# A convolution, LRU and gating layer on eight cores: input rows prepared one tile earlier, convolution groups placed in other slots, zeros multiplied at the start

### What is the reference?

```python
u = _rmsnorm(h, g_norm)                    # x * rsqrt(mean(x^2) + EPS) * g
z = u @ w_in                               # 1024 -> 5 x 1024
a_val, a_glu, a_gate, b_x, b_gate = ...    # the five parts of z
v = a_val * jax.nn.sigmoid(a_glu)
v, new_a = _causal_dwconv(v, buf_a, w_dw_a, b_dw_a)          # 31 taps a channel
v = jax.nn.silu(_layernorm(v, ln_g, ln_b)) * jax.nn.silu(a_gate)
xb, new_b = _causal_dwconv(b_x, buf_b, w_conv_b, b_conv_b)   # 4 taps
# _rglru: r, i = sigmoid(xb @ w_r + b_r), sigmoid(xb @ w_i + b_i), by head
# a = exp(-8 r softplus(-lam));  h_t = a h_(t-1) + sqrt(1 - a^2) (i xb)
yb, h_last = _rglru(xb, h0, w_r, b_r, w_i, b_i, lam)
yb = yb * jax.nn.silu(b_gate)
mix = jnp.concatenate([v, yb], axis=-1) @ w_out
h = h + mix
pe = (p @ w_pe) * jax.nn.sigmoid(h @ w_pg)
y = _rmsnorm(h + pe, g_final)              # and the new states
```

### Which lines change?

- **Input.** Tile t+1 is prepared a tile ahead. ACT takes the squares of blocks 0 to 7 before the first bx copy, 8 to 11 at the end of slot 0, 12 to 15 and the sample rows in slot 1. The scaling of tile 1 is done before slot 0, that of tiles 2 and 3 at the end of slots 0 and 1. PE's transposes of tile u+1 stand in slot u behind each pair of av and ag, DVE's weighting behind each glu.
- **Roots.** The Sqrt on ACT and the reciprocal on DVE, for the input and for the final norm, become two small operations on POOL: times 1/D plus EPS, then a power with exponent -0.5 from a new tile `mhalf`.
- **Zeros.** Before the first transpose PE multiplies a zeroed cv16 into psS[0] 60 times (512 columns each); `stats(0)` later starts that bank anew.
- **Convolution groups.** Slots 4 to 23 take one each, 24 to 29 two each. vI of group i+4 is spread right after group i; the weight casts are put into slots by the tables `CAST_AT` and `PRE_AT`. The shifted sample states are sent in slot 10 (before: 12), the last two fetches after the loop.
- **Slots 28 to 31.** bg stands before the gates on PE, `tanh_bg` before the gate trio on ACT, `bg_silu` before `b_first` on DVE.

```diff
-CONV_AT = [[] if u < 4 or u >= 30 else [2 * (u - 4), 2 * (u - 4) + 1] if u < 8 else [2 * u - 28, 2 * u - 27] if u >= 28 else [u]
-           for u in range(NU)]
+CONV_AT = [[] if u < 4 or u >= 30 else [u - 4] if u < 24 else [2 * u - 28, 2 * u - 27] for u in range(NU)]
+SPREAD_AT = [[] for u in range(NU)]
+for _i in range(NU):
+    _w = max(3, 4 * (_i // 4) - 1)
+    SPREAD_AT[max([_w] + [u for u in range(NU) if _i - 4 in CONV_AT[u]])].append(_i)
...
+            pe.wait_ge(v_const, 2)
+            for k in range(60):
+                pe.matmul(psS[0][:], lhsT=onesb[:], rhs=cv16[:], start=True, stop=True)
...
-                for c, nt in A1_AT[u]:
+                for j, (c, nt) in enumerate(A1_AT[u]):
                     inproj(c, nt, ("av", c, nt), e_av)
                     inproj(8 + c, nt, ("ag", c, nt), e_ag)
+                    if u < 3:
+                        turn_x(4 * u + 4 + 2 * j)
+                        turn_x(4 * u + 5 + 2 * j)
...
-                gates(u)
-                if u in (1, 2):
-                    turn_x(4 * u + 4)
-                    turn_x(4 * u + 5)
+                if u < 28:
+                    gates(u)
                 inproj(32 + u // 4, u % 4, ("bg", u), e_bg)
-                if u == 0:
-                    turn_x(4)
-                    turn_x(5)
+                if u >= 28:
+                    gates(u)
                 if u < 3:
-                    turn_x(4 * u + 6)
-                    turn_x(4 * u + 7)
...
-            for k in range(4):
+            for k in range(8):
                 square_x(k)
-            root_x(0)
             bx_copy(0)
...
-                gate_exp(u)
+                if u < 28:
+                    gate_exp(u)
                 tanh_bg(u)
+                if u >= 28:
+                    gate_exp(u)
                 if u == 0:
-                    for k in range(4, 8):
+                    for k in range(8, 12):
                         square_x(k)
-                    root_x(1)
...
+            def root_x(t):
+
+                for k, n, R in ((4 * t, 4, 128), (16, 1, NS))[:1 + (t == NT - 1)]:
+                    pool.wait_ge(a_sqx, k + n)
+                    pool.tensor_scalar(out=ssq[:R, k:k + n], in0=ssq[:R, k:k + n], scalar1=1.0 / D, scalar2=EPS, op0=ALU.mult,
+                                       op1=ALU.add).then_inc(p_rs, 1)
+                    pool.wait_ge(p_rs, 2 * t + 1 + 2 * (k == 16))
+                    pool.wait_ge(p_zero, 3)
+                    pool.tensor_tensor(out=rstd[:R, k:k + n], in0=ssq[:R, k:k + n], in1=mhalf[:R, 0:1].to_broadcast([R, n]),
+                                       op=ALU.pow).then_inc(p_rs, 1)
```

More of the change, by code:

```diff
@@ L56 @@
         A1_NO[_a] = len(A1_NO)
-CONV_AT = [[] if u < 4 or u >= 30 else [2 * (u - 4), 2 * (u - 4) + 1] if u < 8 else [2 * u - 28, 2 * u - 27] if u >= 28 else [u]
-           for u in range(NU)]
+CONV_AT = [[] if u < 4 or u >= 30 else [u - 4] if u < 24 else [2 * u - 28, 2 * u - 27] for u in range(NU)]
[3 more added lines that the diff above has]
+    SPREAD_AT[max([_w] + [u for u in range(NU) if _i - 4 in CONV_AT[u]])].append(_i)
+CAST_AT = [[] for u in range(NU)]
+for _n in range(RING, 40):
+    _u = slot_done(_n - RING)
+    if 10 <= _n < 37:
+        _u += 1
+        while _u < 31 and (len(CAST_AT[_u]) >= (2 if _u % 4 == 0 or _u >= 28 else 0 if _u % 4 == 3 else 1) or any(CAST_AT[_u + 1:])):
+            _u += 1
+    CAST_AT[_u].append(_n)
+PRE_AT = [[] for u in range(NU)]
+_k = 0
+for _u in range(4, NU):
+    for _i in range(0 if _u % 4 == 3 else 2 if _u % 4 == 1 and _u < 28 else 1):
+        if _k < 26:
+            PRE_AT[_u].append(_k)
+            _k += 1
+assert _k == 26
 A_S = {k: i + 1 for i, k in enumerate(["bx", "gs", "ths", "tri", "as", "a2", "ms", "msq", "std", "a2r", "ls", "gts"])}
@@ L958, in norm_y @@
                 g0 = s - s % 2
[L959 to L961 removed]
+                dve.wait_ge(p_ry, 2 * (s // 2) + 2)
                 dve.wait_ge(d_gfb, 16)
@@ L980, in _ @@
                 uT_scale(k)
+            pre_rows(1)
             for u in range(NU):
@@ L990, in _ @@
                     glu(c, nt)
-                    if u in (1, 2) and j == 0:
-                        pre_rows(u + 1)
+                    if u < 3:
+                        uT_scale(4 * u + 4 + 2 * j)
+                        uT_scale(4 * u + 5 + 2 * j)
+                        if u == 2 and j == 1:
+                            uT_scale_s()
                 if u >= 2:
@@ L1117, in diag_b, with root_y @@
                                    in1=wcb_sb[:, c, :].unsqueeze(2).to_broadcast([128, KB, 128]), op=ALU.mult).then_inc(p_dB, 1)
+            def root_x(t):
[7 more added lines that the diff above has]
+                                       op=ALU.pow).then_inc(p_rs, 1)
+            def root_y(s):
+                R = rows_of(s)
+                g0 = s - s % 2
+                pool.wait_ge(a_sqy, s + 1)
+                pool.tensor_scalar(out=sq2[:R, g0:s + 1], in0=sq2[:R, g0:s + 1], scalar1=1.0 / D, scalar2=EPS, op0=ALU.mult,
+                                   op1=ALU.add).then_inc(p_ry, 1)
+                pool.wait_ge(p_ry, 2 * (s // 2) + 1)
+                pool.tensor_tensor(out=sq2[:R, g0:s + 1], in0=sq2[:R, g0:s + 1], in1=mhalf[:R, 0:1].to_broadcast([R, s + 1 - g0]),
+                                   op=ALU.pow).then_inc(p_ry, 1)
             def pre_rows(t):
-                pool.wait_ge(v_rstd, t + 1 + (t == NT - 1))
+                root_x(t)
+                pool.wait_ge(p_rs, 2 * t + 2)
                 for r in range(2, 4):
@@ L1168, in _ @@
                     load_wri(u // 4 + 2)
-                for n in range(RING, len(PIECES)):
-                    if slot_done(n - RING) == u:
-                        cast(n)
-                if 5 <= u < 31:
-                    pre_cast(u - 5)
+                for n in CAST_AT[u]:
+                    cast(n)
+                for k in PRE_AT[u]:
+                    pre_cast(k)
             pool.wait_ge(v_mixB, NU)
@@ L1198, in _ @@
                                    in1=wdw_sb[:, c, 0:30].unsqueeze(1).to_broadcast([128, NS, 30]), op=ALU.mult).then_inc(p_smp, 1)
+            for s in list(range(1, 16, 2)) + [16]:
+                root_y(s)
         @block.sync
```

90 lines of the change are left out of this document (29 added, 61 removed).

### Where does the old version spend its time?

How to read it: one execution, slowest core, us unless ns; L and a number is a source line. 1 busy time by engine, 2 the same in 40 slices (tenths; PEclk the granted TensorE clock), 3 DMA queues, 4 the chain that set the end, 5 groups by cost and what they waited for, 6 DMA issues and landing times.

```text
span 805.3 us, 11470 instructions; the slowest of 8 cores (795.1 to 805.3 us)
## 1 busy us (share of the span) xinstructions
PE 659.2 (82%) x3340; PEld 298.8 (37%) x3340; DVE 446.3 (55%) x591; ACT 415.5 (52%) x596; POOL 242.0 (30%) x224
## 2 busy tenths in 40 slices
PE   0656749676799997999999866788899999999982
PEld 0222324232344443444444322333344444444431
DVE  0341363555557876677777765755543555454444
ACT  3155453534366756466666536655633445544454
POOL 4423230532343524334353511355525000000000
PEclk9988789888999999999999987999999999999997
DMA  8940002611373784646363646271164232233111
GB/s 173 244 137 0 1 0 70 121 52 37 89 152 62 156 157 106 151 94 156 84 155 77 137 116 175 62 244 55 55 188 144 80 86 71 79 109 105 56 52 57
DMA packets 52284, 83.47 MB, mean 104 GB/s; under 512 B 9760, under 2 KB 31136, under 8 KB 51504
## 3 DMA queue, kind: packets, MB, share of 16 engines
q1 hardware_dynamic: 42176, 62.95, 25.4%
q0 software_dynamic: 10048, 19.78, 16.0%
HBM read 81.10 MB, written 30.24 MB: 138 GB/s over the span
## 4 chain that ended last, share of the span: by engine, by line
PE 50%; DVE 15%; ACT 13%; issue 13%; DMA 7%; POOL 1%; DVEq 1%; ACTq 0%; SPq 0%; POOLq 0%
PE psg L407 18%; PE psg L496 14%; PE psg L519 7%; DVE xb L909 5%; PE psg L471 4%; DMA cscr<-stage 3%; DVE xb L903 2%; PE psg L431 2%; DMA xrow<-x_p 2%; ACT th L647 2%; PE psg L530 2%; ACT L647 2%; ACT bxb L633 2%; DVE mixB L917 1%; ACT asq L682 1%
## 5 line engine op out<-in xcount | busy, mean ns | idle before, releaser
L407 PE MATMUL psg<-uT,ring 128*128 128x512 bf16 x1024 | 253.5, 401 | 16.2 <-DVE uT L853 9.3
L407 PEld LDWEIGHTS psg<-uT,ring 128*128 128x128 bf16 x1024 | 102.7, 102 | 149.4 <-issue 47.5
L1104 POOL TENSOR_TENSOR T<-maskb,w_sb 128x1152 bf16<-128x1152 bf16 x32 | 69.4, 2173 | 108.5 <-PE psg L440 108.5
L1111 POOL TENSOR_TENSOR asq<-aa 128x512 f32<-128x512 f32 x32 | 35.4, 1107 | 132.5 <-ACT aa L671 132.5
L440 PE MATMUL psg<-vI,T 128*128 128x512 bf16 x288 | 69.0, 386 | 6.8 <-DMA vI<-vscr 6.8
L471 PE MATMUL psg<-uT,ring 128*128 128x512 bf16 x256 | 60.5, 386 | 11.9 <-DVE cvN L932 8.7
L519 PE MATMUL psg<-wpg_sb,h1T 128*128 128x512 bf16 (+1 forms) x272 | 61.5, 379 | 3.2 <-ACT h1T L723 3.2
L633 ACT ACTIVATE bxb<-psg 128x512 bf16<-128x512 f32 x32 | 42.3, 1321 | 37.5 <-PE psg L407 37.5
L496 PE MATMUL psg<-wo_sb,mixB 128*128 128x512 bf16 x256 | 60.5, 379 | 0.0
L496 PE MATMUL psg<-wo_sb,cvN 128*128 128x512 bf16 x248 | 58.7, 379 | 0.0
L909 DVE TENSOR_TENSOR_SCAN xb<-aa,hst,xb 128x512 f32<-128x512 f32 x24 | 51.6, 2150 | 5.8 <-DVE xb L903 5.8
(11 more groups left out here) (170 smaller groups left out, 1056.7 us busy)
## 6 DMA issues: line engine op xcount, KB each, us to landing
ring<-w_in POOLq DMA_DIRECT2D x40, 256.0 KB, 10.3
xrow<-x_p SPq DMA_DIRECT2D x16, 512.0 KB, 24.6
cscr<-stage SPq DMA_DIRECT2D x32, 256.0 KB
cvN<-cscr SPq DMA_DIRECT2D x8, 1024.0 KB, 17.5
cvh<-x_p SPq DMA_DIRECT2D x16, 512.0 KB, 4.3
y_p<-cvh SPq DMA_DIRECT2D x16, 512.0 KB, 3.1
vscr<-vch SPq DMA_DIRECT2D x8, 512.0 KB, 2.7
vI<-vscr SPq DMA_DIRECT2D x32, 128.0 KB
```

The costliest lines, as they stand in the source:

```text
L407: i = pe.matmul(ps[:], lhsT=w[:, kc * 128:(kc + 1) * 128], rhs=uT[:, kc, nt * TN:(nt + 1) * TN], start=(kc == 0), stop=(kc == 7))
L1104: pool.tensor_tensor(out=T[i_ % 2][:].rearrange("p a (b c) -> p (a b) c", c=32), in0=maskb[:].unsqueeze(1).to_broadcast([128, 36, 32]), in ...
L1111: pool.tensor_tensor(out=a2[u % 2][:], in0=aa[u % 2][:], in1=aa[u % 2][:], op=ALU.mult).then_inc(p_a2, 1)
```

### How long did it take before?

| | us |
|---|---|
| median of two runs (808.09 to 810.34) | 809.21 |
| the profiled execution, device time | 806.8 |
| its span on the slowest core (core 1) | 805.3 |
| spans of the eight cores | 795.1 to 805.3 |
| PE busy | 659.2 (82%) |
| DVE busy | 446.3 (55%) |
| ACT busy | 415.5 (52%) |
| POOL busy | 242.0 (30%) |

### What did the forecast say?

Slots 0 to 2 were bound by input preparation in a row with their work, 4 to 7 by PE's wait for cvh, 8 to 11 by PE. Terms summed to -30.6 from 806.8, 776.2, forecast 777; range 757 to 792 (0.81).

### What happened to the run time?

Faster: a run takes 3.9% less time than it did.

| | before | after |
|---|---|---|
| median, us | 808.07 (10 runs) | 776.79 (11 runs) |
| ratio, 95% interval | | 0.9614 (0.9593 to 0.9635) |
| profiled execution, us | 806.8 | 775.87 |
| span of its slowest core, us | 805.3 (core 1) | 774.3 (core 3) |

Some executions of every kernel run with the cores of one die or both at a lower granted clock and take longer: the medians of the table are of all runs, while the ratios, and the medians further down, leave such runs out (776.6 for the changed kernel).

The account below looks back on a forecast made before the run.

Parts of the forecast that it names:

- Slots 0 to 2: First slots: preparing the input a tile ahead takes them from 91.25 to 60 us, -31.2; bounds 54 to 72.
- Slots 4 to 7: One convolution group each in place of two: 48.5 us against 83.21, -34.7; bounds 44.5 to 55.
- the cast of bg(4)'s weights is late: Slot 4: this cast lands 10.9 us after conv_b(4), where PE wants it at 6.7, so +4.2.
- Slots 24 to 27: Two groups each now: 83.21 us against 45.29, +37.9, with four waits for cvh; low bound +9.5.
- cheap double slots at the back: Rival, 0.12: the cvh wait belongs to slots 4 to 7, so slots 24 to 27 cost +9.5 to +25; 748 to 764.
- loop through ACT and DVE: Double slots: priced by latencies from conv_a over ACT's stage and DVE's queue to stats, not by PE's work.
- Slots 8 to 23: -7 us: the one wait for vI, 4.6, goes as vI is spread four groups ahead; bounds -8 to -4.
- Slots 28 and 29: Late slots with two groups before and after the change: 0 us.
- Slots 30 and 31: Last slots: gate trio behind Tanh of bg, which waits for mixB, 2.7 later a slot; +5, bounds 0 to +6.
- The tail: Final norm: two POOL operations replace Sqrt, its table load and a reciprocal; -1.5 us, bounds -2 to +6.
- dear power: Rival, 0.04: a power on POOL takes several us a call; from 5.6 us a call the kernel takes 826, slower.
- dear first call: Case, 0.08: POOL's first power takes longer than the others, paid once at tile 0; for 5 us more, +3, 780.

Follow-up runs that it names:

- x_late: Changed kernel with squares, scalings, transposes and weightings of the input put back where they were, roots still on POOL: 808.98 us, ratio 0.9995.
- no_zeros: Changed kernel without the 60 multiplications of zeros: 775.96 us, ratio 0.9607.
- stats_late: Changed kernel with the second pair of statistics matmuls of a double slot behind conv_b of the next slot: 749.70 us, ratio 0.9278.
- groups_front: Changed kernel with the convolution groups back where they were, two each in slots 4 to 7 and 28, 29: 788.62 us, ratio 0.9758.
- groups_front_quiet: Changed kernel with two groups each in slots 4 to 7 and 28, 29, and both sample-state transfers in slot 5 rather than 10: 779.35 us, ratio 0.9646.
- gates_first: Changed kernel with the gates ahead of bg in slots 28 to 31 too, as before the change: 773.33 us, ratio 0.9573.
- tail16: Changed kernel with the root of the last row block alone (16 sample rows) on ACT and DVE: 774.75 us, ratio 0.9580.
- roots_back: Changed kernel with all roots as before, Sqrt on ACT and reciprocal on DVE, input still a tile ahead: 789.03 us, ratio 0.9763.

### Why the prediction held, and where it missed

The sum came within 0.4 us of what was measured, and that is in part luck: the terms are off by -3.3 to +2.0 us, and these errors cancel.

**Slots 0 to 2.** Right in size (-31.7 for -31.2) and cause: x_late shows that the order alone carries it, no_zeros that the zeros add nothing. The single slots were 21.1, 19.3 and 19.1 for 21, 19 and 20. My allowance for the low clock in slots 0 and 1 was needed (0.90 and 0.86).

**Slots 4 to 7.** Right in size; the step "the cast of bg(4)'s weights is late" was only half of it. Slot 4 took 13.97. The cast was issued at 112.79 and landed 4.2 later, at 117.0; but at 117.07 DVE had also just ended the glu whose bank bg needed, and bg began at 117.26:

```profile
117.26 5.30 PE L431 MATMUL psg<-uT,ring 128*128 128x512 bf16 x16 [1.37 <-DVE vch L884]
```

Two waits ended together, 1.4 us, and behind them bg and the next bx took 5.30 us, where such a pair takes 3.62 at the full clock. The slot cost +2.9, where the prediction had 4.2 of waiting for the cast and nothing for the clock. (Its addends give 48.7, not 48.5.)

**Slots 24 to 27.** Right: +39.0 for +37.9, with the four waits forecast. The choice that mattered was to price a double slot by the one row that showed one, and not by PE's work; stats_late shows why that row held, against the rival of cheap double slots at the back: a wait in PE's order, with the lower clock behind it. The loop through ACT and DVE by which the prediction explained the price isn't the price by itself: it is still there in stats_late, where the four slots take 57.77.

**Slots 8 to 23.** Size about right (-5.8 for -7), the reason not enough. "vI is spread four groups ahead" is in groups_front too, and a wait for vI was there, at 9.4 us in slot 12. What takes that one away is distance, four slots between v and its first convolution, or the two state transfers out of the way (180.15). The 4.6 of the kernel before stood in slot 16, four slots behind the same two transfers (slot 12 there); whether they caused that wait too, no run shows.

**Slots 28 and 29.** The step "0: two groups before and after" missed. The kernel before waited 2.2 us for vI there:

```profile
PE psg L440 <- DMA vI<-vscr: 2.2, 1, 2.2
```

That went by the same distance: groups_front_quiet, without it, waits 2.3 again and takes 34.36, 3.6 more than the changed kernel. So the groups' place accounts for all of the 3.3, and 1.3 beyond the wait itself stays open. bg first is worth 0.5 with the groups moved (gates_first).

**Slots 30 and 31.** Mechanism right, the term mis-sized: +7.0 for +5, and above its bound of +6. 2.7 a slot was read off slot 31. The gate trio of slot 29 is late too, with the Sqrt pair and then bx and bias behind it: from conv_b(30) to DVE's bf16 copy there are 4.7 us (451.18 to 455.91), and 3.2 before (488.19 to 491.40). That is the missing 1.5, beside twice 2.7.

**The tail.** The term -1.5 missed in its parts. From the first matmul of w_out to the readout of the last square it takes 2.2 less (210.5 before, 208.3 after), and 0.8 less to the last output, so taking the roots off ACT was worth 3.0. But the span's end comes 3.3 later behind the last output, which tail16 ties to POOL's last operation. roots_back agrees: 3.4 more to the last output, 3.2 less behind it. So the roots gained nothing net at the end. Another 1.2 less is in the gate stage, by the clock at which its first matmuls began (70.15 us in place of 71.34; on the eight cores 70.2 to 70.4, 70.2 to 71.9 before, and 71.7 to 72.8 in gates_first), for which the prediction had no term.

**The dear power** fell: 1.04 us for the first root as for the later ones, 0.69 in the tail. That is dearer than the 0.40 of the earlier trace rows and than the 1 us given as a sign, and covered. **The dear first call** fell with it: the first power of the program takes 1.04 us (at 20.35) as the second does (35.25). The Trainium skill, "GPSIMD Engine Reference", 2.1 Instruction dispatch, has about 6 us of code loading with the first call to a freshly loaded kernel; this trace shows none for the power.

### What carries over to other kernels?

Before moving work between stages, ask what a second copy of it costs in the stage that receives it: the double slots cost as much at the back as at the front. What made them dear was one in-order wait with independent work queued behind it; putting the waiting pair one step later gained 27 us, where moving the groups gained 2.6 at most. Preparation that stands in a row with the work it feeds is worth a stage ahead: 31 us here. A move that frees one engine pays only where that engine is the bound. Price a stage by a row that shows its pattern, and check each reason as well as each size, since in slots 4 to 7 and 8 to 23 the sizes were about right for reasons that were not.

### What was not expected of the hardware?

- The program's end came 6.1 us after the last output was issued when POOL's last operation had begun 8.2 us before the end, and 2.9 us after it when POOL had been done for longer (kernel before, tail16). No view names what ends it.
- A power on POOL takes 1.04 us for 128x4 and 0.69 for 128x2; with its hand-overs a root there (2.1 us) takes what a Sqrt with its table load took.
- The gate stage took 70.15 us or up to 72.8 with the same instructions; the difference lies in its first matmuls (1.89 us for eight in the changed kernel at 493.77, at a granted clock of 1.00; 8.27 for 24 in gates_first at 487.92, at 0.64).
